# Prompt attention over query tiles as a three-step pipeline, widest tile first, its work handed out in eight shares

### What is the reference?

```python
def indexer_scores(q_idx, w_idx, k_idx):
    r = jax.nn.relu(jnp.einsum('bthd,bsd->bths', q_idx, k_idx).astype(jnp.float32))
    return jnp.einsum('bths,bth->bts', r, w_idx.astype(jnp.float32))

def select_keys(scores, q_pos, k_pos, topk):
    admissible = k_pos[None, None, :] <= q_pos[None, :, None]
    masked = jnp.where(admissible, scores, -jnp.inf)
    _, sel = lax.top_k(masked, topk)
    valid = sel <= q_pos[None, :, None]
    return sel, valid

def sparse_attend(q, k_sel, v_sel, valid):
    ...
    s = jnp.einsum('bthgd,btshd->bthgs', qg, k_sel).astype(jnp.float32) * (HEAD_DIM ** -0.5)
    s = jnp.where(valid[:, :, None, None, :], s, -jnp.inf)
    p = jax.nn.softmax(s, axis=-1).astype(v_sel.dtype)
    o = jnp.einsum('bthgs,btshd->bthgd', p, v_sel)
```

### What does the change do?

The tiles are taken from the widest to the narrowest. Five phases follow one another; in phase j the index sums are those of the j-th tile, the rounds those of the tile before it, and the heads those of the tile before that, and the last phase has the sixteen heads of the two narrowest tiles, alternating. Every phase is cut into eight shares: each engine does, in each share, an eighth of the index heads, then an eighth of the rounds, then an eighth of the heads. Inside the heads, scores of head n, transposes of head n - 1 and value products of head n - 2 stand together. The accumulator and the work tile get two buffers, the bias and the output one per tile, the statistics four. The addition of the bias and the row maximum become one VectorE instruction. The output stores are waited for once, at the end.

```diff
--- before.py
+++ after.py
@@ -713,20 +713,44 @@
 def prompt_attention(nc, kept, attn_rows, ident):
     qT, kT, qiT, kiT, v, wi = (kept[x] for x in ("qT", "kT", "qiT", "kiT", "v", "wi"))
     ROUNDS = TOPK_PROMPT // 8
+    QS = list(range(NP_TILES - 1, -1, -1))
+    HEAD_ORDER = ([(q, h) for q in QS[:-2] for h in range(HEADS)]
+                  + [(q, h) for h in range(HEADS) for q in QS[-2:]])
+    PHASES = []
+    for j in range(NP_TILES + 1):
+        idx = QS[j] if j < NP_TILES else None
+        choose = QS[j - 1] if 1 <= j <= NP_TILES and QS[j - 1] >= 1 else None
+        first = HEADS * (j - 2)
+        heads = [] if j < 2 else list(range(first, first + HEADS if j < NP_TILES else len(HEAD_ORDER)))
+        PHASES.append((idx, choose, heads))
+    STEPS = 8
+    def width(q):
+        return (q + 1) * P
+    def share(items, step):
+        return items[step * len(items) // STEPS:(step + 1) * len(items) // STEPS]
     with ExitStack() as ctx:
         st = Stage(nc, ctx, "pat")
         r = [st.sb(f"relu{b}", [P, SEQ]) for b in range(2)]
-        acc = st.sb("acc", [P, SEQ])
-        work = st.sb("work", [P, SEQ])
+        acc = [st.sb(f"acc{b}", [P, SEQ]) for b in range(2)]
+        work = [st.sb(f"work{b}", [P, SEQ]) for b in range(2)]
         best = st.sb("best", [P, 8])
-        bias = st.sb("bias", [P, SEQ])
+        bias = [st.sb(f"bias{q}", [P, width(q)]) for q in range(NP_TILES)]
         s = [st.sb(f"s{b}", [P, SEQ]) for b in range(2)]
         p = [st.sb(f"p{b}", [P, SEQ]) for b in range(2)]
         pT = [st.sb(f"pT{b}", [P, SEQ]) for b in range(2)]
-        stat = st.sb("stat", [P, 2, 4])
-        out = [st.sb(f"out{b}", [P, HEADS, HD]) for b in range(2)]
+        stat = st.sb("stat", [P, 4, 4])
+        out = [st.sb(f"out{q}", [P, HEADS, HD]) for q in range(NP_TILES)]
         ps_i = [st.ps(f"ps_i{b}", [P, 512]) for b in range(2)]
         ps_s = [st.ps(f"ps_s{b}", [P, 512]) for b in range(2)]
         ps_t = [st.ps(f"ps_t{b}", [P, 512]) for b in range(2)]
@@ -735,8 +759,8 @@
         relued = st.sem("relued")
         summed = st.sem("summed")
         masked = st.sem("masked")
+        first_masked = st.sem("first_masked")
         dve_done = st.sem("dve_done")
...
         scored = st.sem("scored")
         shifted = st.sem("shifted")
         s_ready = st.sem("s_ready")
@@ -745,130 +769,185 @@
         pT_ready = st.sem("pT_ready")
         mixed = st.sem("mixed")
         head_out = st.sem("head_out")
+        inverted = st.sem("inverted")
         stored = st.dma_sem("stored")
         block = ctx.enter_context(nc.Block())
+        LAST = len(HEAD_ORDER)
+        def walk(index, choose, head):
+            for j, (q, c, heads) in enumerate(PHASES):
+                for step in range(STEPS):
+                    if q is not None:
+                        for h in share(list(range(IDX_HEADS)), step):
+                            index(j, q, h)
+                    if c is not None:
+                        choose(j - 1, c, share(list(range(ROUNDS)), step), step == STEPS - 1)
+                    for k in share(heads, step):
+                        head(k)
+            for k in range(LAST, LAST + 2):
+                head(k)
         @block.tensor
         def _(pe):
...
+            def index(j, q, h):
+                n = j * IDX_HEADS + h
+                W = width(q)
+                if n >= 2:
+                    pe.wait_ge(relued, n - 1)
+                lo = (h % 2) * IDX_DIM
+                nc.tensor.matmul(ps_i[n % 2][:, 0:W], qiT[lo:lo + IDX_DIM, h // 2, q * P:(q + 1) * P],
+                                 kiT[lo:lo + IDX_DIM, 0:W], start=True, stop=True).then_inc(idx_scored, 1)
+            def scores(n):
+                q, h = HEAD_ORDER[n]
                 if n >= 2:
                     pe.wait_ge(shifted, n - 1)
...
+                nc.tensor.matmul(ps_s[n % 2][:, 0:width(q)], qT[:, h, q * P:(q + 1) * P],
+                                 kT[:, h // GROUP, 0:width(q)], start=True, stop=True).then_inc(scored, 1)
+            def turn(n):
+                q, h = HEAD_ORDER[n]
+                pe.wait_ge(p_ready, n + 1)
+                if n >= 2:
+                    pe.wait_ge(pT_ready, n - 1)
+                for b in range(q + 1):
+                    last = nc.tensor.transpose(ps_t[n % 2][:, b * P:(b + 1) * P], p[n % 2][:, b * P:(b + 1) * P], ident[:, :])
+                last.then_inc(p_turned, 1)
+            def mix(n):
+                q, h = HEAD_ORDER[n]
+                g = h // GROUP
+                pe.wait_ge(pT_ready, n + 1)
+                if n >= 2:
+                    pe.wait_ge(head_out, n - 1)
+                for b in range(q + 1):
+                    last = nc.tensor.matmul(ps_o[n % 2][:, 0:HD], pT[n % 2][:, b * P:(b + 1) * P],
+                                            v[:, b, g * HD:(g + 1) * HD], start=(b == 0), stop=(b == q))
+                last.then_inc(mixed, 1)
+            def head(n):
+                if n < LAST:
+                    scores(n)
+                if 1 <= n <= LAST:
+                    turn(n - 1)
+                if n >= 2:
+                    mix(n - 2)
+            walk(index, lambda *_: None, head)
         @block.scalar
         def _(act):
...
+            def index(j, q, h):
+                n = j * IDX_HEADS + h
+                W = width(q)
+                act.wait_ge(idx_scored, n + 1)
+                if n >= 2:
+                    act.wait_ge(summed, n - 1)
+                nc.scalar.activation(r[n % 2][:, 0:W], ps_i[n % 2][:, 0:W], ACT.Relu).then_inc(relued, 1)
+            def head(n):
+                if n < LAST:
+                    q, h = HEAD_ORDER[n]
+                    W = width(q)
                     act.wait_ge(s_ready, n + 1)
                     if n >= 2:
                         act.wait_ge(p_turned, n - 1)
...
+                    if n >= 4:
+                        act.wait_ge(head_out, n - 3)
+                    nc.scalar.activation(p[n % 2][:, 0:W], s[n % 2][:, 0:W], ACT.Exp, bias=stat[:, n % 4, 1:2],
+                                         accum_out=stat[:, n % 4, 2:3]).then_inc(p_ready, 1)
+                if 1 <= n <= LAST:
+                    m = n - 1
+                    W = width(HEAD_ORDER[m][0])
+                    act.wait_ge(p_turned, m + 1)
+                    if m >= 2:
+                        act.wait_ge(mixed, m - 1)
+                    nc.scalar.copy(pT[m % 2][:, 0:W], ps_t[m % 2][:, 0:W]).then_inc(pT_ready, 1)
+            walk(index, lambda *_: None, head)
+        biased = [(j + 1) * (2 * ROUNDS + 1) for j in range(NP_TILES)]
         @block.gpsimd
         def _(pool):
...
+            pool.memset(bias[0][:, :], 0.0).then_inc(first_masked, 1)
+            pool.wait_ge(first_masked, 1)
+            nc.gpsimd.affine_select(out=bias[0][:, :], in_=bias[0][:, :], compare_op=ALU.is_ge, fill=NEG,
+                                    base=0, pattern=[[-1, P]], channel_multiplier=1).then_inc(first_masked, 1)
+            for j, q in enumerate(QS):
+                W = width(q)
                 if q == 0:
...
-                pool.wait_ge(stored, 16 * (q + 1))
+                    continue
+                pool.wait_ge(summed, (j + 1) * IDX_HEADS)
+                if j >= 2:
+                    pool.wait_ge(dve_done, biased[j - 2])
+                nc.gpsimd.affine_select(out=work[j % 2][:, 0:W], in_=acc[j % 2][:, 0:W], compare_op=ALU.is_ge, fill=NEG,
+                                        base=q * P, pattern=[[-1, W]], channel_multiplier=1).then_inc(masked, 1)
+            count = 0
+            for q in QS:
+                pool.wait_ge(head_out, 1 + max(i for i, (t, _) in enumerate(HEAD_ORDER) if t == q))
+                pool.dma_start(attn_rows[q * P:(q + 1) * P, :], out[q][:, :, :].rearrange("p h d -> p (h d)")).then_inc(stored, 16)
+                count += 16
+            pool.wait_ge(stored, count)
         @block.vector
         def _(dve):
             own = Own(dve, dve_done)
...
+            def index(j, q, h):
+                n = j * IDX_HEADS + h
+                W = width(q)
+                dve.wait_ge(relued, n + 1)
+                if h == 0:
+                    if j >= 2:
+                        dve.wait_ge(masked, j - 1)
+                    nc.vector.tensor_scalar(acc[j % 2][:, 0:W], r[n % 2][:, 0:W], wi[:, q, h:h + 1], None, ALU.mult).then_inc(summed, 1)
+                else:
+                    dve.wait_ge(summed, n)
+                    nc.vector.scalar_tensor_tensor(out=acc[j % 2][:, 0:W], in0=r[n % 2][:, 0:W], scalar=wi[:, q, h:h + 1],
+                                                   in1=acc[j % 2][:, 0:W], op0=ALU.mult, op1=ALU.add).then_inc(summed, 1)
+            def choose(j, q, rounds, last):
+                W = width(q)
+                if rounds and rounds[0] == 0:
+                    dve.wait_ge(masked, j + 1)
+                for _ in rounds:
+                    own(nc.vector.max(best[:, :], work[j % 2][:, 0:W]))
```

(53 more changed lines are left out.)

### What does the profiler show before the change?

The page is one execution under the profiler, slowest core; times in us unless marked ns, Lnnn a source line. Parts: engine busy times, 40 slices in busy tenths (PEclk is TensorE's granted clock), DMA queues, the critical chain, the costliest instruction groups (busy, mean ns, idle before and its releaser), DMA issues. The chain is left out here.

```text
span 4600.7 us, 45939 instructions
## 1 busy us (share of the span) xinstructions
PE 3565.5 (77%) x14700; PEld 2338.5 (51%) x14700; DVE 2971.0 (65%) x4200; ACT 479.9 (10%) x907; POOL 1413.7 (31%) x1139
## 2 busy tenths in 40 slices
PE   4478995255799779669967675576899999999992
PEld 1168880233233467469856552232466666666660
DVE  4419999465677321359879885777666665566665
ACT  0022220222000121022111110000000000000000
POOL 0104430600466023133045542444322222222222
PEclk7659995566899789879989997888999999999996
DMA  8824336300222223332389999999999998999987
GB/s 309 310 93 128 114 120 260 115 10 10 92 100 102 66 71 115 127 102 92 103 348 422 422 420 376 394 397 394 408 385 377 376 376 320 396 375 376 376 311 285
DMA packets 279476, 1147.20 MB, mean 249 GB/s; under 512 B 30137, under 2 KB 86985, under 8 KB 177065
## 3 DMA queue, kind: packets, MB, share of 16 engines
q0 software_dynamic: 86976, 604.41, 33.0%
q1 hardware_dynamic: 183578, 500.90, 30.1%
q10 hardware_dynamic: 8800, 40.34, 2.4%
HBM read 1102.58 MB, written 47.17 MB: 250 GB/s over the span
## 5 line engine op out<-in xcount | busy, mean ns | idle before, releaser
L2700 PE MATMUL peer_ps_y<-peer_v,peer_w 128*128 128x512 f32 x2048 | 910.4, 606 | 226.6 <-DVE peer_w L2770 192.7
L2700 PEld LDWEIGHTS peer_ps_y<-peer_v,peer_w 128*128 128x128 f32 x2048 | 395.5, 195 | 732.1 <-issue 732.1
L2797 DVE SCALAR_TENSOR_TENSOR peer_acc<-peer_ring,peer_weight,peer_acc 128x2048 f32<-128x2048 f32 x256 | 601.5, 2350 | 96.0 <-DVE peer_acc L2780 63.3
L2713 PE MATMUL peer_ps_d<-dense_hT,peer_u 128*128 128x256 f32 x2688 | 583.6, 379 | 0.0
L2713 PEld LDWEIGHTS peer_ps_d<-dense_hT,peer_u 128*128 128x128 f32 x2688 | 510.7, 190 | 78.4 <-issue 10.0
L2680 POOL DMA_INDIRECT peer_ring<-in_peer_v,peer_place x256 | 317.3, 1239 | 126.0 <-POOL peer_place L2676 68.9
L2676 POOL COPY peer_place<-experts 128x3 int32 (+2 forms) x129 | 25.6, 198 | 1029.0 <-DVEq L2799 993.2
L549 PE MATMUL inp_ps<-inp_w,hT 128*128 128x458 f32 x1536 | 323.0, 372 | 23.6 <-POOL inp_w L530 17.6
L2795 DVE CUSTOM_DVE_ANT_0 peer_ring<-peer_ring,peer_h 128x2048 f32<-128x2048 f32 x128 | 293.3, 2291 | 60.8 <-DVE peer_acc L2780 34.9
L2780 DVE TENSOR_TENSOR peer_acc<-peer_acc,peer_ps_y 128x512 f32<-128x512 f32 x256 | 175.8, 687 | 232.8 <-PE peer_ps_y L2700 158.3
L549 PEld LDWEIGHTS inp_ps<-inp_w,hT 128*128 128x128 f32 x1536 | 290.2, 189 | 56.1 <-issue 26.1
(11 more groups left out here) (417 smaller groups left out, 4460.3 us busy)
## 6 DMA issues: line engine op xcount, KB each, us to landing
peer_v<-in_peer_v SPq DMA_DIRECT2D x128, 1024.0 KB, 11.7
peer_u<-in_peer_u_tiles SPq DMA_DIRECT2D x84, 1024.0 KB, 9.6
ada_w<-in_w_ada SPq DMA_DIRECT2D x32, 2048.0 KB, 10.2
ada_w<-in_w_ada SPq DMA_DIRECT2D x32, 1024.0 KB, 7.4
dgate_u<-in_peer_u_tiles SPq DMA_DIRECT2D x32, 1024.0 KB, 10.2
ins_w<-in_w_in POOLq DMA_DIRECT2D x32, 916.0 KB, 7.0
inp_raw<-in_w_in SPq DMA_DIRECT2D x64, 458.0 KB, 3.5
outp_raw<-in_w_out SPq DMA_DIRECT2D x32, 512.0 KB, 3.9
```

The lines of the kernel that those rows point to most:

```text
L2700: last = nc.tensor.matmul(ps_y[q % 2 * DENSE + t][:, :], w[:, e, t * P:(t + 1) * P], v[q][:, e, :], start=(e == 0), stop=(e == FOUR - 1))
L2713: last = nc.tensor.matmul(ps_d[e % 2][:, 0:DT], u[e][:, k, :], hT[:, k, :], start=(k == 0), stop=(k == KD - 1))
L2797: own(V.scalar_tensor_tensor(out=acc[:, t, :], in0=ring[r][:, :], scalar=weight[:, t, bass.ds(i * SHARE + n, 1)], in1=acc[:, t, :], op0=AL ...
```

### What were the times without the change?

| what | us |
|---|---|
| median of three runs | 4590.13 |
| the profiled execution, its time and its span | 4602.55 and 4600.7 |
| prompt attention, from its first instruction to that of the next stage | 913.5 to 1134.1 |
| VectorE in it: index sums (11.8 at 512 wide, 9.7 at 384, 7.7 at 256, 5.6 at 128) | 34.8 |
| VectorE in it: rounds and bias of three tiles | 58.4 |
| VectorE in it: score addition 15.7, maximum 15.6, negation 4.9, reciprocal 5.2, division 11.2 | 52.6 |
| ScalarE's reading of the exponential's sum, each | 0.19 |
| ScalarE's copy of a transposed head, 512 wide, each | 0.59 |

### What was expected?

Prompt attention was taken to be bound by latency, VectorE and TensorE taking turns; its steps summed to 191 us against 221, 30 us gained, giving 4560 us, between 4542 and 4577.

### Faster or slower?

New time over old: 0.9928, so faster.

The changed kernel took 4556.57 us (median of 4 runs, 4549.77 to 4561.29) against 4586.48 us of the kernel before (4 runs, 4582.82 to 4593.86): a ratio of 0.9928, 95% interval 0.9909 to 0.9948, so 24 to 42 us gained. The profiled execution took 4560.24 us with a span of 4558.4.

The account below looks back on a forecast made before the run.

Parts of the forecast that it names:

- laying heads, rounds and index sums of three tiles into the same time: Prompt attention: heads of one tile, rounds of the next and index sums of a third share the time; 30 us gained.
- The sum: Prompt attention by steps: 22 + 37 + 42 + 35 + 21 + 26 + 8 = 191 us, against 221.
- index sums of the widest tile: Start of prompt attention: only these index sums run alone, 22 us at a granted clock of 0.51.
- its rounds with the next index sums: Second phase: widest tile's rounds 26 us and the 384-wide tile's index sums some 11, 37 us.
- the two phases with three tiles: Third and fourth phases: VectorE's own work about 42 and 35 us, plus 21 us of waits over 16 shares.
- the narrow heads: Last phase: sixteen heads of both narrow tiles, TensorE busy 12.3 and 12.1 us before, taken in turns 26 us.
- store and barrier: End of prompt attention: drain, store and barrier take 8 us.
- The bubble: Each of 16 three-tile shares: VectorE waits about 1.3 us behind ScalarE's exp and copy, 21 us in all.
- The merged operation: Prompt attention's heads: maximum merged into score addition takes 15.6 us of reductions off VectorE, leaving about 128 us busy.
- The other side: The 16 shares: each waits out a whole head chain, some 4 us, costing 43 us more, near 4603; slower given 0.03.
- Nearly whole: Prompt attention runs alone between two barriers, so time it loses comes off the kernel's end nearly whole.

### Why was the prediction right, and where its reasons were not?

**The forecast.** 4560 us between 4542 and 4577 was predicted; 4556.57 us was measured. That it came so close is luck: prompt attention gained 46.5 us by the traces instead of the 30 forecast, 7.5 us were given back in the next stage, and most of the gain has another cause than the one that was forecast.

**The cause.** The prediction put the gain down to laying heads, rounds and index sums of three tiles into the same time, and said nothing of the new order inside the heads. That step failed. The main cause of the measured gain is the packed order of the heads: TensorE now makes scores of head n, transposes of n - 1 and values of n - 2 together, so that it no longer waits for ScalarE's copy of the very head it has just transposed. With the overlap kept and the old order of the heads, prompt attention took 243.4 us against 174.1 with the packed order, longer than the 220.6 of the kernel before; the order of the heads is all that differs between these two. With the overlap taken out and the packed order kept it took 180.6 us, and one 512-wide head followed the other every 2.20 us where it was 3.13, at full clock in both. The heads took 97.0 us before and 59.3 there; the merged operation alone left the 3.13 us as they were and made 6.8 of the difference at most, and a higher clock in two of the four tiles made another part that was not told apart. This second comparison also has another order of tiles and one wait for all stores in it. The overlap by itself thus costs time here; over packed heads it gains 6.5 us by the traces, some 12 by the timed runs (4568.93 without it), which spread as much.

**The sum.** The terms, predicted and measured in the trace of the change: index sums of the widest tile 22, 24.2; its rounds with the next index sums 37, 34.6; the two phases with three tiles 42 + 35 of VectorE's work and 21 of waits, together 98, against 47.7 + 38.1 = 85.8; the narrow heads 26, 24.7; store and barrier 8, 4.8. Together 191, 174.1. Most of the miss is in the two phases with three tiles. VectorE's work there was mis-sized: the trace of the kernel before gives about 38 us (rounds 19.3, index sums 7.6, heads 16.3 less 5.5 of maxima) and 30 (14.9, 5.6, 14.2 less 4.4), not 42 and 35, and 35.5 and 29.4 were measured; VectorE waited 16.5 us before the index sums, where 21 stood. Two smaller terms were misread as well: the table of the kernel before has 9.7 us for the 384-wide index sums, not 11, and the 12.1 us of TensorE for the 256-wide heads come from a stretch that ends 3.4 us before those heads do (14.2 in all).

**The bubble.** That VectorE would wait in each of 16 shares behind ScalarE's exponential and copy was right, 1.2 us each in one phase and 0.9 in the other, where 1.3 was predicted. It is shown: with VectorE taking the head ahead of the rounds, so that ScalarE works under the rounds, the waits fell from 16.5 to 2.2 us, prompt attention to 155.7 and the kernel to 4532.73 us. So this bubble takes 18 us from the change as it stands.

**The merged operation.** 15.6 us of reductions off VectorE was right, less 2.6 us for reading the accumulators. What that is worth depends on the rest. Splitting the operation again in the changed kernel cost 12.0 us of prompt attention. In the kernel before, merging it alone left the widest heads 3.13 us apart, VectorE's wait for the mixed values grew from 32.2 to 43.5 us, and the kernel took 4585.15 us against 4589.40: there most of the reductions lay beside the chain that runs through TensorE and ScalarE.

**The other side.** The kernel was said to end near 4603 us if each share waited out a head's whole chain, some 4 us. That way is real, and worse than was said: with the old order of the heads VectorE waited 4.7 us in a share on the mean and the kernel took 4625.24 us. What keeps the change from it is the packed order, which the prediction did not see.

**Nearly whole.** Time lost between the two barriers was to come off the end nearly whole. But the sample attention behind it went from 39.4 to 46.9 us, the same matmuls at a granted clock of 0.50 instead of 0.78 at first. That leaves 39.0 us on the path. From the turned weights of the sample attention on, the two traces agree to 0.2 us, which is partly chance, as that rest ran from 3421 to 3431 us over all eight traces. The timed runs say 30 us, 24 to 42 by the interval. The traced execution of the kernel before took 4602.55 us, longer than all its 24 timed runs (4580.03 to 4600.70), and its widest index sums ran at about half the clock, 21.7 us where the same code took 15.1 in the kernel with the merged operation alone. These 6.6 us may be why the traces show more than the 30.

### What carries over to other kernels?

Order the steps of one item across engines first, so that each engine finds the item before it finished when its turn comes; only then lay other work beside it. In queues that are worked off in order, added work does not fill a wait but stands behind it: over unpacked heads the overlap cost 36 us (243.4 against 207.2, some 8 of them the widest index sums at half the clock), over packed ones it gained 6.5, and 24.9 once VectorE fed ScalarE before its own long rounds and not behind them. To tell such parts of a change apart, build all four corners; the trace of the change alone shows a well filled engine and names no cause.

### What did the runs show of the hardware?

The row maximum came almost free with the addition of the bias: the 512-wide merged instruction took 0.691 us, the plain addition 0.692 and the separate reduction 0.686; only 0.083 us for reading the accumulator comes on top.

TensorE's clock moved whole stages that no edit touched. The sample attention stayed at a granted clock of 0.50 (1.2 GHz) from its first matmul to the turned weights in the traces of five kernels, 46.7 to 46.9 us, and was granted 0.71 to 0.78 in its first part in three, 39.4 to 40.8 us. In the kernel before, the clock stood at 0.50 just the same at the start of this stage, and rose to 1.00 some 9 us later. TensorE had run at 1.00 to the end of prompt attention there and in the changed kernel, and 3.2 us of extra transposes there changed nothing. The idle time of TensorE ahead of the stage does not sort them: 2.71, 4.60, 5.10, 5.77 and 5.78 us where the clock stayed low, 4.62, 4.63 and 5.80 where it rose. The widest index sums took 21.7 us at 0.53 in one trace and 15.1 at 1.00 in another, behind the heads of the 384-wide tile in both. The Trainium skill ("TensorE: Matmul & The Clock Gate", Part 1) says that the gate's activity window runs freely, so that the moment of the rise differs from run to run. Whether a rise that comes in three traces and not in five is of that kind, no run here shows. Why the clock stayed low for a whole stage with TensorE busy 21.5 of its first 26.5 us stays open.
